# Moving the attention value sums behind a projection unit in a hybrid attention and linear-attention step

## The edit

In a step that has projection units, the value sums of tile s-2 are put in the list right behind the first unit and no longer ahead of the transposes aX. Steps without units keep the old order. The list is common, so VectorE's evacuation of the value sums moves too, and the turn of the two banks with it.

```diff
         if three:
             stages.append(("aN",) + three)
-        if two:
+        if two and not units:
             stages.append(("aV",) + two)
         if one:
             stages.append(("aX",) + one + (0,))
         for n, u in enumerate(units):
             unit(*u)
+            if n == 0 and two:
+                stages.append(("aV",) + two)
             if n == 0 and now[1] == 1:
                 stages.append(("cache", now[0]))
                 if now[0] + 1 < H:
```

## The program it belongs to

```python
def diff_attend(q, k, v, lam, mask):
    """q (B,Tq,H,2,dk), k (B,Tk,H,2,dk), v (B,Tk,H,dv), mask (Tq,Tk) bool or None -> (B,Tq,H,dv)."""
    s = jnp.einsum('bqhmd,bkhmd->bhmqk', q, k).astype(jnp.float32) * (DA_DK ** -0.5)
    if mask is not None:
        s = jnp.where(mask, s, -jnp.inf)
    p = jax.nn.softmax(s, axis=-1)
    a = p[:, :, 0] - lam * p[:, :, 1]
    return jnp.einsum('bhqk,bkhv->bqhv', a.astype(v.dtype), v)
```

## Where the time went without the edit

| what | before |
|---|---|
| median of 3 runs | 978.73 us (977.66 to 979.01) |
| profiled execution | 977.96 us, span 976.2 us |
| TensorE busy with matmuls | 931.3 us, 95% of the span |
| VectorE, ScalarE busy | 470.4 us (48%), 351.7 us (36%) |
| share of TensorE in the chain that ended last | 90% |
| mean granted TensorE clock | 0.985 of full speed |

### One profiled run, no edit

One profiled execution on the slowest core, in us unless ns is written; L12 is line 12 of the kernel. 1 busy time (PEld: TensorE's weight loads), 2 busy tenths in 40 slices (PEclk: granted clock), 3 DMA queues, 4 the chain that ended last, 5 costly groups with the idle time before them and its releaser, 6 DMA issues.

```text
span 976.2 us, 16617 instructions
## 1 busy us (share of the span) xinstructions
PE 931.3 (95%) x6744; PEld 858.4 (88%) x6744; DVE 470.4 (48%) x1093; ACT 351.7 (36%) x847; POOL 90.6 (9%) x199
## 2 busy tenths in 40 slices
PE   4999999999999999999999999999999799979997
PEld 3999999999999999989899888989988699978884
DVE  5522176651216665244555553654465656561322
ACT  5444244432334443234533443443344322130100
POOL 1001033310102222000000000000000000000000
PEclk9989999999999999999999999999999799989999
DMA  8111111213110203250112101220313654331221
GB/s 273 34 47 44 44 46 46 89 45 95 44 44 23 64 20 111 64 173 25 43 45 77 45 22 50 72 66 1 88 45 122 202 182 133 132 130 44 87 107 54
DMA packets 86319, 75.12 MB, mean 77 GB/s; under 512 B 3698, under 2 KB 78083, under 8 KB 86115
## 3 DMA queue, kind: packets, MB, share of 16 engines
q1 hardware_dynamic: 86242, 74.05, 24.5%
HBM read 54.32 MB, written 19.73 MB: 76 GB/s over the span
## 4 chain that ended last, share of the span: by engine, by line
PE 90%; DVE 4%; ACT 2%; issue 2%; DMA 1%; POOL 0%; SPq 0%; POOLq 0%; ACTq 0%; DVEq 0%
PE proj_bank L1322 18%; PE proj_bank L1324 18%; PE proj_bank L1323 17%; PE score_banks L1322 6%; PE score_banks L1323 6%; PE score_banks L1324 6%; PE turn_bank L1543 4%; PE score_banks L1510 4%; PE turn_bank L1527 2%; PE score_banks L1446 1%; PE turn_bank L1461 1%; PE turn_bank L1403 1%; DVE branches_lo L1195 1%; PE turn_bank L1464 1%; DMA x_rows<-in_x_prompt 1%
## 5 line engine op out<-in xcount | busy, mean ns | idle before, releaser
L1322 PE MATMUL proj_bank<-x_hi,w_hi 128*128 128x352 f32 x1080 | 357.5, 331 | 0.5 <-DVE w_lo L567 0.5
L1324 PE MATMUL proj_bank<-x_hi,w_lo 128*128 128x352 f32 x1080 | 348.7, 323 | 0.0
L1323 PE MATMUL proj_bank<-x_lo,w_hi 128*128 128x352 f32 x1080 | 348.0, 322 | 0.0
L1322 PEld LDWEIGHTS proj_bank<-x_hi,w_hi 128*128 128x128 f32 x1080 | 204.5, 189 | 2.9 <-issue 2.0
L1323 PEld LDWEIGHTS proj_bank<-x_lo,w_hi 128*128 128x128 f32 x1080 | 204.8, 190 | 0.0
L1324 PEld LDWEIGHTS proj_bank<-x_hi,w_lo 128*128 128x128 f32 x1080 | 204.0, 189 | 0.0
L567 DVE TENSOR_TENSOR w_lo<-w_raw,w_hi 128x1024 fp32r<-128x1024 f32 x53 | 64.8, 1223 | 81.9 <-ACT w_hi L563 81.8
L924 ACT ACTIVATE probs<-score_banks,softmax_stats 128x128 f32<-128x128 f32 (+8 forms) x72 | 51.2, 713 | 77.8 <-DVE softmax_stats L1214 72.8
L1322 PE MATMUL score_banks<-branches_hi,w_hi 128*128 128x352 f32 x192 | 64.7, 337 | 2.2 <-DVE branches_lo L1195 2.1
L1322 PE MATMUL score_banks<-w_out_hi,mixed_hi 128*128 128x512 f32 (+2 forms) x160 | 60.5, 378 | 5.6 <-DVE w_out_lo L567 5.6
L1323 PE MATMUL score_banks<-branches_lo,w_hi 128*128 128x352 f32 x192 | 63.4, 330 | 0.0
(11 more groups left out here) (165 smaller groups left out, 1253.5 us busy)
## 6 DMA issues: line engine op xcount, KB each, us to landing
w_raw<-in_w_in SPq DMA_DIRECT2D x45, 512.0 KB, 4.3
merge_tanh_scratch<-feature_stage SPq DMA_DIRECT2D x16, 528.0 KB, 3.1
feature_stage<-merge_tanh_scratch SPq DMA_DIRECT2D x8, 528.0 KB, 4.2
merge_tanh<-merge_tanh_scratch SPq DMA_DIRECT2D x8, 528.0 KB, 4.1
x_rows<-in_x_prompt SPq DMA_DIRECT2D x8, 512.0 KB, 8.1
branch_out<-in_x_prompt SPq DMA_DIRECT2D x8, 512.0 KB, 4.0
out<-branch_out SPq DMA_DIRECT2D x8, 512.0 KB, 2.6
gla_branch_scratch<-branch_out SPq DMA_DIRECT2D x1, 2112.0 KB, 8.1
```

Of the source, the lines that this page charges most:

```text
L1322: nc.tensor.matmul(out, wh, xh, start=first, stop=False)
L1323: nc.tensor.matmul(out, wh, xl, start=False, stop=False)
L1324: return nc.tensor.matmul(out, wl, xh, start=False, stop=last)
```

## Measured

Slower: a run takes 2.0% more time than it did.

| what | before | after |
|---|---|---|
| median of 4 runs each | 978.19 us (975.33 to 979.01) | 997.75 us (996.93 to 998.6) |
| ratio | | 1.0205, 95% interval 1.0181 to 1.023 |
| profiled execution | 977.96 us, span 976.2 us | 997.03 us, span 995.2 us |
| PE busy | 931.3 us, 95% | 934.1 us, 94% |

A forecast was written before the change was run, and what follows sets the result against it. TensorE was taken to bound the attention steps, with matmuls for 95% of the span. 979 + 16 (holes) + 4 (VectorE in one-unit steps) - 7 (taken off) = 992 us, 8 times in 10 between 983 and 1000; slower: 91%.

The forecast's parts named there:

- a hole in TensorE lengthens the step: Attention steps: TensorE makes up 90% of the chain of waits, so a hole in it lengthens the kernel almost in full.
- a hole of 1.5 us behind the scores of each head's sample tile: Sample tile: transposes can't start earlier, so about 1.5 us of value sums moves out and leaves the hole open.
- one of 0.8 us behind those of its first tile: Step after the sample tile: mask ends by about 581.2, the difference at 581.92, leaving 0.8 us open.
- Behind the scores of tile 7: At tile 7 scores and difference are both long and end together, so no loss.
- 16 us for the holes themselves: Holes between scores and transposes in the attention steps: some 4 us a head, 16 us for four heads.
- the estimate from the slopes with the number of keys: Tiles between the first and tile 7: holes of 0.1 to 0.5 us, from the slope of scores and difference.
- the steps with a lone unit: About 15 one-unit steps: VectorE's value-sum operations before the evacuation the difference waits behind cost about 0.3 us each, 4 us.
- 7 us taken off: Deducted for token-transpose waits (2.8 us), existing waits for the difference (2.6 us) and doubt whether every hole is paid in full.

## Looking back

### Why the prediction was right, and which terms were off

**The main cause.** The value sums filled the time in which TensorE waits for VectorE's difference of probabilities. Behind a projection unit they no longer do, so a hole, a time in which TensorE stands idle, is left open: TensorE's wait for the difference rose from 2.6 to 18.0 us. With the moved order kept and only the difference computed earlier, 14 of the 19.6 us came back; the same early difference in the kernel before changed nothing (ratio 0.9996, 0.9984 to 1.0007). So most of the loss is this hole and the lower clock that followed it in two places; the rest is mainly waits for PSUM banks, argued from the traces.

**Right: a hole in TensorE lengthens the step.** The prediction rested on TensorE being busy 95% of the span. It named a hole of 1.5 us behind the scores of each head's sample tile and one of 0.8 us behind those of its first tile; the trace has 1.54 and 0.75 us. The steps grew by 0.9 to 1.5 us and by 0.6 us. The two sample steps that grew least (0.9 and 1.0 us) lost a wait of 0.6 to 0.7 us for a token evacuation at the same time. Behind the scores of tile 7, the last full tile of a head, no hole was foreseen and the trace shows none. Its steps grew by 0.0 to 0.4 us, the larger ones with 0.21 us of a bank wait. On how such holes are read, the Trainium skill, Perfetto Trace Analysis, Identifying Performance Opportunities (Optimization Strategy), says that a gap repeated through a stretch can mean too little SBUF or PSUM for the next tile. Here the trace differs for the main gap: 18.0 us of it end at an operation of VectorE, and only 7.0 us (4.9, 1.5 and 0.6) are the last transpose's waits for a bank being evacuated.

**Too large: 16 us for the holes themselves.** The prediction added up 16 us of holes over the four heads. The wait for the difference grew by 15.4 us, but 2.6 us of that is what VectorE's queue behind a lone unit adds in four places. The holes themselves are 12.8 us. The four sample tiles and three first tiles make 8.4 us, close to what was named for them. The other tiles make 4.4 us where the estimate from the slopes with the number of keys had left about 7 us. That the total of the wait comes near 16 us is luck.

**Wrongly split: the steps with a lone unit.** The prediction gave 4 us, 0.3 us in each of 15 steps, for VectorE's three operations on the value sums, which there stand just before the evacuation that the difference waits behind. The mechanism is as said: in one such place it pushed the evacuation by 0.67 us and the hole grew by 0.67 us. But it showed in four places only, 2.6 us together. Missed altogether was a second path. With two groups of transposes the last transpose takes the PSUM bank of the value sums, so it waits for their evacuation: 4.9 us where it was 0.9 us. A step has one or two projection units; when the sums were moved only in the steps with two, that wait was 0.9 us again and the kernel lost 8.3 us. Of the 19.7 us in the changed kernel's attention steps the other 11.5 us are 1.6 us of lower clock and 9.9 us in the lone-unit steps and those behind them, holes of their own included. The Trainium skill, Perfetto Trace Analysis, Tensor Engine Instruction, calls ScalarE, VectorE and GpSimd strict FIFO; the trace agrees: in the same place of the changed kernel VectorE began the evacuation of the last transpose only at 630.31, behind its work on the value sums, though that transpose had started at 629.32.

**Too large: 7 us taken off.** It stood for shorter waits behind the token transposes, for waits for the difference that were there already, partly in the tail, and for doubt about the size of the holes. Back came 1.8 us: the last transpose's waits for the token and value evacuations went from 3.9 to 2.1 us. The two waits for the difference that the trace before had (1.46 and 1.17 us) stand in the attention steps and not in the tail, and they grew, to 1.88 and 2.22 us. They are the largest holes, behind the scores of tile 2 of the first head and of tile 1 of the third. In both VectorE works 1.26 us on the attention's gate while TensorE waits, ahead of the difference. In the third head:

```profile
600.18 1.26 DVE L1079 SCALAR_TENSOR_TENSOR da_gate<-da_gate,feature_stage 128x1056 f32<-128x1056 f32 x1 [3.81 <-ACT feature_stage L826]
601.35 0.35 DVE L1257 SCALAR_TENSOR_TENSOR branch_out<-turn_bank,branch_norm_gains,da_gate 128x128 f32<-128x128 f32 x1
```

So 5.2 us too much was taken off.

**Not in the sum: the clock.** After these two holes TensorE ran at half its clock for a while, which cost 1.3 and 1.6 us; the section on the hardware has the numbers. Over the attention steps the account is 19.7 us: 15.9 us more idle time of TensorE and 3.8 us more busy time, of which the clock is 2.9 us. Outside these steps the two traces differ by -0.6 us, which gives the 19.0 us between the two spans; what makes up the last 0.9 us of busy time wasn't isolated.

**The number.** The holes and the queue were put 4.6 us too high, the bank waits and the clock, 6.9 us, were left out, and 5.2 us too much was taken off. These partly cancel, so it is in part luck that 992 us came within 6 us of the measured 997.75 us.

### What to carry to other kernels

Where an engine waits at a fixed place for another's result, look for what work stands in that gap before moving it: the value sums seemed to delay the transposes behind them, and the transposes couldn't have started earlier. Compare the release of the next item with the end of the item before the one to be moved; if both come together only because of the moved work, its whole time becomes idle. Moving work also moves its evacuation in a queue that is worked off in order, and the turn of shared banks. Count those for the steps that have least other work between.

### What the runs showed of the hardware

A hole of about 2 us in TensorE can be followed by a stretch at half clock, and the same hole can pass without. In the step of tile 1 of the third head the transposes waited 2.2 us for the difference in two kernels. The windows over this step, first in the changed kernel (columns: us, then busy time of PE, PEld, DVE, ACT and POOL, granted clock, DMA share, GB/s):

```profile
599.44:613.39 13.95, 11.73 (x67) 10.72 (x66) 5.68 (x16) 4.13 (x14) 0.55 (x1) 0.88 0.31 86
```

then a stretch inside it, 0.5 us behind the hole:

```profile
603.00:606.50 3.50, 3.50 (x15) 3.50 (x14) 1.94 (x6) 2.14 (x6) 0.35 (x1) 0.52 0.62 167
```

and the whole step with only the two-unit steps moved:

```profile
594.65:607.00 12.35, 10.14 (x68) 9.12 (x67) 5.68 (x16) 4.13 (x14) 0.55 (x1) 1.00 0.36 97
```

A granted clock of 0.52 is close to the lower of the two levels, 1.2 GHz; the upper is 2.4 GHz. Behind the hole of 2.22 us the projection's matmuls then take 0.49 us each and not 0.32 us, and the step is 1.6 us longer (13.95 against 12.35 us). In the other kernel a hole of 2.21 us at the same place left the clock at 1.00. The other dip of the changed kernel followed a hole of 1.88 us in step 2, at 428 us; the kernel before had a hole of 1.46 us there, at full clock. Step 2 in the changed kernel, then in the kernel before:

```profile
425.03:437.79 12.76, 10.88 (x61) 10.27 (x61) 6.33 (x15) 3.92 (x10) 0.00 (x0) 0.87 0.36 103
```

```profile
426.28:437.29 11.01, 9.55 (x61) 8.82 (x60) 6.23 (x15) 3.91 (x10) 0.00 (x0) 1.00 0.42 118
```

The step grew by 1.75 us: 0.42 us is the longer hole, and 1.33 us is the same work taking longer. With only the two-unit steps moved the same dip followed the same hole of 1.88 us; with the difference computed early a hole of 1.87 us at this place left the clock at 1.00. That kernel has its dip elsewhere, behind a wait of 2.34 us for a bank:

```profile
468.49:478.37 9.88, 9.56 (x54) 7.56 (x53) 5.68 (x15) 3.94 (x9) 0.55 (x1) 0.83 0.12 35
```

The same step took 8.30 us at full clock in the changed kernel, and a wait of 2.52 us at a later place was not followed by a dip. Of the seven holes between 1.87 and 2.52 us in the attention steps of these kernels four were followed by a lower clock, at 1.3 to 1.6 us each. What decides it isn't shown.

The Trainium skill, TensorE: Matmul & The Clock Gate, Part 1, says that the number of matmuls that run slowly at a kernel's start differs from run to run of one kernel. No two profiles of one kernel were compared here, so it isn't shown that the dips above would fall in the same places again. The mean granted clock of the four runs of the changed kernel was 0.981 to 0.985.
